# Modulation weights loaded as four column slices instead of four row slices, in a one-core diffusion trunk

## What was changed

Piece j of an ada call now holds columns 512j to 512j + 511 of all 1024 rows, that is, for each partition eight rows of 512 floats, each a run of 2 KB in memory. The transfers keep their number, size, buffers and order in the list. TensorE waits for all four pieces of a call before its first matmul, since each k now reads from all of them. `ada_mm` goes up once per call, after the 64th matmul, and `freed` makes the buffers of all four pieces wait for that. The matmuls themselves, their order and their shapes stay the same.

```diff
             if k == "ada":
-                return "ada_mm", 4 * (3 * what[1] + what[2]) + what[3] + 1
+                return "ada_mm", 3 * what[1] + what[2] + 1
...
             if k == "ada":
-                rows, cols = 2 * P * what[3], 2048 * what[2]
-                return a["w_ada"][what[1]][rows:rows + 2 * P, cols:cols + 2048].rearrange("(k p) n -> p k n", p=P), 2
+                c = 4 * what[2] + what[3]
+                return a["w_ada"][what[1]][:, 512 * c:512 * c + 512].rearrange("(k p) n -> p k n", p=P), KD
...
-                    sp.dma_start(piece(slot, n, {"pool": 256, "ada": 2048}.get(what[0], 512)), src) \
+                    sp.dma_start(piece(slot, n, 512) if what[0] != "pool" else piece(slot, n, 256), src) \
...
+                slots = [arrived(("ada", i, q, j)) for j in range(4)]
                 for k in range(KD):
-                    if k % 2 == 0:
-                        w = piece(arrived(("ada", i, q, k // 2)), 2, 2048)
                     for j in range(4):
-                        last = mm(bank[7][32 * j:32 * j + 32, :], condT[:, k, :], w[:, k % 2, 512 * j:512 * j + 512],
+                        last = mm(bank[7][32 * j:32 * j + 32, :], condT[:, k, :], piece(slots[j], KD, 512)[:, k, :],
                                   start=k == 0, stop=k == KD - 1)
-                    if k % 2:
-                        last.then_inc(s("ada_mm"), 1)
+                last.then_inc(s("ada_mm"), 1)
...
-                dve.wait_ge(s("ada_mm"), 4 * n + 4)
+                dve.wait_ge(s("ada_mm"), n + 1)
```

## What the kernel has to compute

```python
for i in range(DEPTH):                                   # 4 layers
    mod = silu(cond) @ w_ada[i] + b_ada[i]               # w_ada[i]: 1024 x 6144
    sh1, sc1, g1, sh2, sc2, g2 = split(mod, 6)
    h = rmsnorm(x, norm_g[i, 0]) * (1 + sc1) + sh1
    y = (hyena, gla, fnet, pool)[i](h)                   # another token mixer in each layer
    x = x + g1 * y
    h = rmsnorm(x, norm_g[i, 1]) * (1 + sc2) + sh2
    x = x + g2 * hier_moe(h)                             # 16 experts, all their weights are read
return rmsnorm(x, final_g)
```

## The kernel as it stood

| | |
|---|---|
| median of 3 runs | 1685.56 us (1684.96 to 1687.83) |
| the profiled execution's own time | 1684.96 us |
| its span in the profile | 1683.2 us |
| mean granted clock of TensorE | 0.95 of full |
| bytes read from memory | 549 MB, 327 GB/s over the span |

### Profiler output for the unedited kernel

The page is one execution under the profiler, slowest core; times in us unless marked ns, Lnnn a source line. Parts: engine busy times, 40 slices in busy tenths (PEclk is TensorE's granted clock), DMA queues, the critical chain, the costliest instruction groups (busy, mean ns, idle before and its releaser), DMA issues.

```text
span 1683.2 us, 18811 instructions
## 1 busy us (share of the span) xinstructions
PE 1514.9 (90%) x7661; PEld 837.4 (50%) x7666; DVE 334.4 (20%) x839; ACT 316.0 (19%) x552; POOL 81.4 (5%) x89
## 2 busy tenths in 40 slices
PE   7999787999998899988999987979999875999996
PEld 3666445444443557674444443745444443444443
DVE  4333533011011213223100102131001024110102
ACT  3211003111111322223111113221110143111112
POOL 1000411100000000010000001100000011000001
PEclk8999898999999899998999998989999987999998
DMA  9788887699999666595899997938999992799994
GB/s 324 312 327 363 360 317 283 234 384 392 397 393 403 251 258 248 203 395 203 319 397 392 393 398 303 349 123 318 397 394 392 396 393 85 289 392 397 393 392 156
DMA packets 203428, 551.95 MB, mean 328 GB/s; under 512 B 4883, under 2 KB 6582, under 8 KB 190950
## 3 DMA queue, kind: packets, MB, share of 16 engines
q1 hardware_dynamic: 201050, 545.78, 85.2%
q0 software_dynamic: 1568, 4.55, 0.9%
q10 hardware_dynamic: 748, 0.74, 0.1%
HBM read 548.96 MB, written 2.10 MB: 327 GB/s over the span
## 4 chain that ended last, share of the span: by engine, by line
PE 68%; DMA 17%; DVE 5%; SPq 3%; issue 3%; ACT 2%; POOL 1%; POOLq 0%; DVEq 0%
PE bank L725 20%; DMA ring<-in_moe_w 17%; PE bank L677 12%; PE bank L757 8%; PE bank L636 5%; PE bank L710 5%; PE bank L765 3%; SPq L354 3%; PE bank L506 2%; PE bank L520 2%; PE bank L787 1%; PE bank L653 1%; POOL hT L1721 1%; PE bank L901 1%; PE bank L954 1%
## 5 line engine op out<-in xcount | busy, mean ns | idle before, releaser
L725 PE MATMUL bank<-ring,arena 128*64 128x512 f32 x2048 | 464.3, 609 | 39.3 <-DMA ring<-in_moe_w 36.4
L725 PEld LDWEIGHTS bank<-ring,arena 128*64 128x64 f32 x2048 | 153.0, 140 | 332.4 <-issue 318.8
L757 PE MATMUL bank<-ring,arena 128*64 128x512 f32 x896 | 200.1, 599 | 3.1 <-DVE arena L1353 1.7
L710 PEld LDWEIGHTS bank<-arena 128*128 128x128 f32 x1024 | 126.3, 202 | 28.4 <-issue 22.7
L710 PE MATMUL bank<-arena 128*128 128x128 f32 x1024 | 134.8, 288 | 2.1 <-DVE arena L1333 2.1
L1350 DVE TENSOR_TENSOR arena<-arena,bank 128x512 f32<-128x512 f32 x32 | 22.0, 688 | 556.5 <-PE bank L725 474.1
L757 PEld LDWEIGHTS bank<-ring,arena 128*64 128x64 f32 x896 | 62.7, 138 | 120.9 <-issue 116.8
L765 PE MATMUL bank<-arena 128*128 128x256 f32 x512 | 119.1, 386 | 0.0
L677 PE MATMUL bank<-hT,ring 128*128 128x256 f32 x512 | 113.9, 384 | 1.7 <-DVE hT L1317 1.7
L765 PEld LDWEIGHTS bank<-arena 128*128 128x128 f32 x512 | 94.6, 190 | 37.5 <-issue 26.0
L677 PEld LDWEIGHTS bank<-hT,ring 128*128 128x128 f32 x512 | 97.7, 192 | 16.0 <-issue 2.7
(11 more groups left out here) (244 smaller groups left out, 1129.9 us busy)
## 6 DMA issues: line engine op xcount, KB each, us to landing
ring<-in_moe_w SPq DMA_DIRECT2D x184, 2048.0 KB, 18.3
ring<-in_w_ada SPq DMA_DIRECT2D x48, 2048.0 KB, 16.9
arena<-in_moe_w SPq DMA_DIRECT2D x8, 2048.0 KB, 19.5
ring<-in_hy_w_in SPq DMA_DIRECT2D x6, 2048.0 KB, 10.5
ring<-in_hy_w_out SPq DMA_DIRECT2D x2, 2048.0 KB, 16.6
ring<-in_gla_w_v SPq DMA_DIRECT2D x2, 2048.0 KB, 9.2
ring<-in_gla_w_g SPq DMA_DIRECT2D x2, 2048.0 KB, 7.9
ring<-in_gla_w_o SPq DMA_DIRECT2D x2, 2048.0 KB, 26.6
```

Of the source, the lines that this page charges most:

```text
L710: last = mm(bank[6 + h][:, (k % 4) * P:(k % 4) * P + P], htok[:, g, k * P:k * P + P], sel[:, g].rearrange("p e n -> p (e n)"), start=g == ...
L725: last = mm(bank[4 + kind][SLOTS * e:SLOTS * e + SLOTS, :], xg[:, k, SLOTS * e:SLOTS * e + SLOTS], piece(moe_slots[i][2 * kind + e], KD, F ...
L757: last = mm(bank[6 + h][SLOTS * e:SLOTS * e + SLOTS, :], hidT[:, f, SLOTS * e:SLOTS * e + SLOTS], w2[e][:, f, h * 512:h * 512 + 512], star ...
```

## A guess before measuring

TensorE was taken to bound the kernel (two thirds of the chain, transfers 17%). Stalls of 8.0 + 5.3 + 5.3 us plus 6.8 for the clock made 25.4 us on 1684.96, forecast 1710 us, range 1700 to 1718.

## On the chip

Change in run time: +1.5%.

| | before | after |
|---|---|---|
| median | 1685.26 us (4 runs, 1681.79 to 1687.83) | 1710.91 us (4 runs, 1710.47 to 1712.85) |
| ratio | | 1.0154, 95% interval 1.0135 to 1.0173 |
| span of the profiled execution | 1683.2 us | 1712.2 us |

The change made the kernel 25.7 us slower; 25.4 was forecast. Three more executions of the changed kernel took 1707.65, 1709.76 and 1714.36 us. The profiled one has a span of 1712.2 us; with the 1.8 us that a time holds beyond its span that is about 1714.0, 3.1 above the median, so the profile overstates the difference a little.

A forecast was written before the change was run, and what follows sets the result against it.

The forecast's parts named there:

- The bound: Whole kernel: TensorE is two thirds of the chain, transfers 17%; what matters is whether later-freed pieces land before TensorE needs them.
- Landing times: Queue for ada pieces: a pair issued together lands 13.7 us after issue (12.4 to 14.1), new pieces 5.5 us apart, old 4.9.
- The three waits: TensorE ahead of ada 4, ada 6 and ada 10: new stalls for late pieces of 8.0, 5.3 and 5.3 us.
- The clock: Behind the stalls at ada 4, 6 and 10: lower TensorE clock costs 3.0, 1.9 and 1.9, together 6.8 us (2.5 to 9.3).
- 3.0 us for ada 4, which is longer than all of these: Ada 4's clock cost, set from its 8.0 us stall against earlier pauses of 2.89 to 5.95 us; bounds 1.9 to 3.1.
- Ada 4 itself should take 9 to 10 us: Sign in TensorE's timeline: the call ada 4 lengthens from 7.05 us to 9 to 10.
- The sum: Whole kernel: 8.0 + 5.3 + 5.3 + 6.8 = 25.4 us slower, giving 1710 us.
- Covers: Ada 2 and ada 3 keep 4.5 and 6.2 us slack; 22 us of idle queue hides the experts' later loads.
- Stalls without the clock: Rival: the stalls at ada 4, 6 and 10 cost 18.6 us with no clock loss, 1703.6 us; chance 0.10.
- More calls stall: Rival: pieces slower than 7.0 us each make ada 2 and ada 3 wait too, about 1731 us; chance 0.08.
- Taken back in the experts: Rival: TensorE's 36.4 us of waits for expert weights shrink by what the stalls cost, 1685 us; chance 0.04.
- Only ada 10: Rival: the convolution hides the stalls at ada 4 and 6, leaving ada 10 with its clock, 1692 us; chance 0.06.

The follow-up runs named there:

- columns_warm: Changed kernel plus matmuls on zeros in TensorE's waits, 30 ahead of ada 4, 20 each ahead of ada 6 and ada 10: 1703.83 us, 7.1 below the changed kernel.
- the second profile: The changed kernel, unaltered, run and profiled once more: 1713.91 us (one run), 3.0 above the changed kernel's median.
- rows_both: Kernel before, row slices kept, but TensorE waits for all four pieces and their buffers come free together at the call's end: 1706.36 us, ratio 1.0123.
- half_blocks: Kernel before with pieces of 512 rows by 1024 columns (4 KB runs), each pair needed and freed per half call: 1687.38 us, ratio 1.0011.
- rows_warm_more: Kernel before with matmuls on zeros in many TensorE pauses, including 17 behind the experts' last pair in three layers: 1675.28 us, ratio 0.9933.

## Afterwards

### Why the prediction was right

*The bound.* Landing against need was the right question. TensorE's only new waits for pieces of `w_ada` are the three that were named; the other nine calls wait for none.

*Landing times.* Forecast 13.7 us for a pair from its issue, measured 13.4 from the end of the call that frees the buffers (167.93 to 181.3, 234.34 to 247.7). The pieces of ada 2 and of the two pairs land 5.4 to 5.5 us apart, forecast 5.5; those of ada 3 5.8 apart (138.1 to 155.4) and the three of ada 10 6.0 (722.9 to 735.0; row slices had 5.6 there).

*The three waits.* Forecast 8.0, 5.3 and 5.3, together 18.6; measured 7.68, 5.08 and 5.00, together 17.8.

*The clock.* The term that was sized too low: forecast 6.8, measured 8.1 in the first profile. Ada 4 took 1.8 more, and what follows to the end of ada 5 another 0.5; ada 6 took 2.7 more, and the projection behind it 1.7 (29.4 from its start to the norm's first sum, against 27.7); ada 10 took 1.4 more and nothing after it. I had set 3.0, 1.9 and 1.9: ada 4 cost 2.3 and ada 6 4.4, more than twice its term and outside its bounds of 0.3 to 3.1. The step that failed is "3.0 us for ada 4, which is longer than all of these": a longer wait was taken to cost more, and the windows above show that it need not. columns_warm bears out the size of the total, 7.1 us by the medians, but not place by place. "Ada 4 itself should take 9 to 10 us" was just missed with 8.9.

*The sum.* 17.8 + 8.1 = 25.9, measured 25.7. The two errors, 0.8 too much and 1.3 too little, nearly cancel, and that the total came out within 0.3 us is luck. The same sum from the second profile is 18.8 + 9.2 = 28.0 (ada 10 alone took 2.7 more there), and the spans of the two profiles grew by 29.0 and 28.9: 1.6 of that is the start, and what is left over, 1.5 and -0.7, is scatter of the other stages.

*Covers.* Ada 2's pieces had landed 4.9 us before use (118.2 against 123.1; 4.5 estimated), ada 3's 5.5 (155.4 against 160.9; 6.2 forecast). The experts took the later start of their loads without a trace: the queue is empty from 306 to 327 us in the changed kernel.

*The rivals.* Stalls without the clock: refuted by columns_warm, which takes the clock's part away and gains 7.1 us. More calls stall: refuted by the pieces, 5.4 to 6.0 us each and not 7, and by ada 2 and ada 3, which wait for nothing. Taken back in the experts: refuted, the 21.3 us with which layer 0's experts begin are 20.6 at their end, and TensorE's waits for expert weights are 37.7 us as against 36.4. Only ada 10: refuted by the shift of 16.9 us at ada 6.

*The layout.* With the same synchronisation, ada 2's four pieces landed 5.0 us apart as row slices (rows_both, from 93.5 + 7.7 to 94.9 + 21.2) and 5.4 apart as column slices. The pair behind ada 3 landed 5.0 apart in rows_both, 5.1 in half_blocks and 5.5 in the changed kernel. The profile counts 36,865 more packets after the change, and the 48 pieces hold 36,864 more runs, so a run is a packet here. The expert pieces, whose 2 KB runs lie back to back, had 5.5 as well, which speaks for the length of the runs and against the skips between them.

The Trainium skill, page "DMA: Bandwidth & Descriptors", section Specifications, has a run of 512 B or more at line rate; the spacings here speak against that. The section "Why small descriptors are slow (HBM only)" of the same page has a fixed overhead of about three cycles for each packet, with 32 B in a beat. An estimate from that page: a run of 2 KB takes 64 + 3 = 67 cycles, where a quarter of an 8 KB run takes 259 / 4 = 64.75, so 3.5% more. The direction is the measured one; the size, 8 to 10%, is not.

### What to carry to other kernels

When the shape of a transfer changes, ask of each piece two things: when its buffer comes free, and when its first byte is needed; then lay both beside the landing time. A ring that is just deep enough loses wherever the slack is smaller than the two moves together, even if the bytes, the matmuls and the order stay the same. At such a place either move alone may cost nothing, as at ada 6 here; at another one alone is enough, as the waiting was at ada 4 and ada 10. A wait of TensorE is paid twice: those of 5 to 8 us here each cost 1.4 to 4.4 us more behind them, at the lower clock, and the longest was not the dearest. Work on zeros in a pause takes that back, if it surely ends before the pause does.

### What was not expected of the hardware

- Sixteen matmuls of 512 columns into one quarter of a bank, one behind the other, take 0.353 us each, four quarters side by side 0.11, and two halves side by side 0.217 (13.9 us for 64). From the halves I had worked out 0.435 for one alone.
- Behind the last pair of experts, where TensorE's program branches on a loaded value, it issued nothing for 4.3 to 4.8 us in rows_warm_more, although a matmul on zeros that waits for nobody stood there first. The pause before the norm in the kernel before looked like a wait for GpSimd alone. That the branch is the reason is not shown: no run leaves it out.
- SP's third and fourth issue for ada 2 take up to 5.5 us with 2 KB runs, where rows_both has at most 0.66 with 8 KB runs. The pieces land evenly all the same.
- The pause of 2.9 us ahead of layer 0's output projection cost 0.3 us in the kernel before and 1.7 us more in the changed one, with the same length. What the pauses cost in clock came out near the forecast in total, but not place by place.
